# First products of both output projections moved into the last head and the last state-space group

## What was changed

In both layers the blocks k = 0 to 3 of the first column half are made earlier, for a part of the token tiles: t = 0 to 2 of 6 in layer 0 (four calls of `out0_fill`, in the last four slots), t = 0 to 2 of 4 in layer 1 (four calls of `out1_fill`, after scan steps 3 and 4 and after output chunks 0 and 1 of the last group). The loads and the splits of these blocks on ACT and DVE move into the same stretches. The output projection then begins with the token tiles left over of blocks 0 to 3. The number of products stays the same.

```diff
+    FILL0 = 4
+    FILL1 = 4
 # ACT, attention: y_load and the new y_hi (wait for the load, copy, issue load k + 1) now stand ahead of it
+                if last and s == LAST:
+                    act.wait_ge(s_g_lat_proj, GROUPS + HEADS)
+                    y_load(0)
+                    y_load(1)
+                if last and LAST < s <= LAST + FILL0:
+                    y_hi(s - LAST - 1)
...
-                        act.wait_ge(s_y_loaded[k % 2], 16 * (k // 2 + 1))
-                        A_.activation(Yhi[:, k, :], Yraw[:, k % 2, :], ACT.Copy).then_inc(s_y_hi, 1)
-                        if 1 <= k < HEADS - 1:
-                            y_load(k + 1)
+                        if k >= FILL0:
+                            y_hi(k)
 # ACT, last state-space group
+            if last:
+                act.wait_ge(s_z_weight_used, 3 * SSM_GROUPS)
+                y1_load(0)
+                y1_load(1)
             for i in range(STEPS):
...
+                if last and i in (1, 2, 4):
+                    y1_hi((0, 0, 1, 0, 2)[i])
...
+                if last and c == 0:
+                    y1_hi(3)
 # DVE
+                if last and LAST + 1 < s <= LAST + 1 + FILL0:
+                    y_lo(s - LAST - 2)
...
+                if last and i in (1, 3, 4):
+                    y1_lo((0, 0, 0, 1, 2)[i])
...
+                if c == 0 and last:
+                    y1_lo(3)
 # TensorE, layer 0
+        def out0_fill(k):
+            w = W_OUT0 + k // 2
+            tile_ready(w)
+            pe.wait_ge(s_gate_ctx, HEADS)
+            pe.wait_ge(s_gate_lat, HEADS)
+            pe.wait_ge(s_y_lo, k + 1)
...
+            for t in range(TT // 2):
+                q = slice(t * P, (t + 1) * P)
+                mm3(tok_bank[t], Yhi[:, k, q], Ylo[:, k, q], wh, wl, k == 0, False)
...
                 next_part(r, s, 1, last)
+                if last and s >= SLOTS + 2 - FILL0:
+                    out0_fill(s - (SLOTS + 2 - FILL0))
...
-                    for t in range(TT):
+                    for t in range(TT // 2 if nh == 0 and k < FILL0 else 0, TT):
 # TensorE, layer 1
                 next_part(i)
+                if last_group and i >= 3:
+                    out1_fill(i - 3)
...
                 next_part(7 + 2 * c)
+                if last_group and c < 2:
+                    out1_fill(2 + c)
...
+        def out1_fill(k):
+            tile_ready(W_OUT1 + k // 2)
+            pe.wait_ge(s_y_lo, HEADS + k + 1)
+            out1_products(k, range(LT - 1))
...
-                    for t in range(LT):
+                    for t in range(LT - 1 if nh == 0 and k < FILL1 else 0, LT):
```

More of the change, by code:

```diff
@@ L712, in _, with y_load, y_hi @@
             weight_hi(W_HEAD0 // 2 + 1, c, c, USES_HEAD0 + 2)
+        def y_load(k):
+            if k >= 2:
+                act.wait_ge(s_y_lo, k - 1)
+            act.wait_ge(s_y_stored, 16 * (k + 1) + STORED)
+            act.dma_start(Yraw[:, k % 2, :], io["y_spill"][k]).then_inc(s_y_loaded[k % 2], 16)
+        def y_hi(k):
+            act.wait_ge(s_y_loaded[k % 2], 16 * (k // 2 + 1))
+            A_.activation(Yhi[:, k, :], Yraw[:, k % 2, :], ACT.Copy).then_inc(s_y_hi, 1)
+            if 1 <= k < HEADS - 1:
+                y_load(k + 1)
+        LAST = (GROUPS - 1) * BLOCKS
         def attention(r, last):
@@ L762, in _ @@
         attention(HEADS // GROUPS - 1, True)
[L765 to L773, removed]
         def out_squares(layer, nh, t, yo, junk):
@@ L952, in cb_hi, with y1_load, y1_hi @@
             A_.activation(Mhi[:], Mf[:], ACT.Copy).then_inc(s_cb_decayed_hi, 1)
+        def y1_load(k):
+            if k >= 2:
+                act.wait_ge(s_y_lo, HEADS + k - 1)
+            act.wait_ge(s_y1_stored, 16 * (k // 2 + 1) + 16)
+            act.dma_start(Y1raw[:, k % 2, :], io["y1_spill"][k // 2, :, k % 2, :]).then_inc(s_y_loaded[k % 2], 16)
+        def y1_hi(k):
+            act.wait_ge(s_y_loaded[k % 2], 16 * (HEADS // 2 + k // 2 + 1))
+            A_.activation(Y1hi[:, k, :], Y1raw[:, k % 2, :], ACT.Copy).then_inc(s_y_hi, 1)
+            if 1 <= k < HEADS - 1:
+                y1_load(k + 1)
         def tokens_out(g, i):
@@ L1039, in _ @@
         ssd(SSM_GROUPS - 1, True)
[L1042 to L1046, removed]
         def out1_hi(i):
@@ L1051, in out1_hi @@
             A_.activation(whi[:, (W_OUT1 + i) % 2], wraw[:, i % NR], ACT.Copy).then_inc(s_weight_hi, 1)
-        act.wait_ge(s_z_weight_used, 3 * SSM_GROUPS)
-        y1_load(0)
-        y1_load(1)
         for nh in range(2):
@@ L1064, in _ @@
                             act.wait_ge(s_y1_stored, 16 * SSM_GROUPS + 16)
[L1065 to L1068, removed]
+                        if k >= FILL1:
+                            y1_hi(k)
                 if nh == 0 and c == 5:
@@ L1245, in head_tile, with y_lo @@
                                     accum_out=modp[:, hs, v:v + 1]).then_inc(s_modulation_sum, 1)
+        def y_lo(k):
+            dve.wait_ge(s_y_hi, k + 1)
+            V_.tensor_tensor(Ylo[:, k, :], Yraw[:, k % 2, :], f(Yhi[:, k, :]), ALU.subtract).then_inc(s_y_lo, 1)
+        LAST = (GROUPS - 1) * BLOCKS
         def attention(r, last):
@@ L1335, in _ @@
         dve.wait_ge(s_gate_columns, 1)
-        for k in range(HEADS):
-            dve.wait_ge(s_y_hi, k + 1)
-            V_.tensor_tensor(Ylo[:, k, :], Yraw[:, k % 2, :], f(Yhi[:, k, :]), ALU.subtract).then_inc(s_y_lo, 1)
+        for k in range(FILL0, HEADS):
+            y_lo(k)
             if k in (7, 11):
@@ L1476, in _, with y1_lo @@
                 V_.tensor_tensor(cumT[H2_:2 * H2_, :], psT[0:H2_, 0:SEQ], f(cumT[0:H2_, :]), ALU.subtract).then_inc(s_sum_rows, 1)
+        def y1_lo(k):
+            dve.wait_ge(s_y_hi, HEADS + k + 1)
+            V_.tensor_tensor(Y1lo[:, k, :], Y1raw[:, k % 2, :], f(Y1hi[:, k, :]), ALU.subtract).then_inc(s_y_lo, 1)
         def variance1(g, c):
@@ L1618, in _ @@
         ssd(SSM_GROUPS - 1, True)
-        for k in range(HEADS):
-            dve.wait_ge(s_y_hi, HEADS + k + 1)
-            V_.tensor_tensor(Y1lo[:, k, :], Y1raw[:, k % 2, :], f(Y1hi[:, k, :]), ALU.subtract).then_inc(s_y_lo, 1)
+        for k in range(FILL1, HEADS):
+            y1_lo(k)
             if k == 7:
@@ L2007, in next_part @@
             project(e, kind, part, i0, i1, w + kind, ((s_q_ctx_proj, s_g_ctx_proj), (s_q_lat_proj, s_g_lat_proj))[part][kind])
+        def out0_fill(k):
[4 more added lines that the diff above has]
+            pe.wait_ge(s_y_lo, k + 1)
+            wh = whi[:, w % 2, 4 * (k % 2):4 * (k % 2) + 4, :].rearrange("p a b -> p (a b)")
+            wl = wlo[:, w % 2, 4 * (k % 2):4 * (k % 2) + 4, :].rearrange("p a b -> p (a b)")
+            for t in range(TT // 2):
+                q = slice(t * P, (t + 1) * P)
+                mm3(tok_bank[t], Yhi[:, k, q], Ylo[:, k, q], wh, wl, k == 0, False)
         def attention(r, last):
@@ L2054, in _ @@
                         pe.wait_ge(s_y_lo, k + 1)
-                    for t in range(TT):
+                    for t in range(TT // 2 if nh == 0 and k < FILL0 else 0, TT):
                         if k == 0:
-                            if nh == 0 and t == 0:
+                            if nh == 0 and t == TT // 2:
                                 pe.wait_ge(s_y_gated, PAIRS * HEADS)
@@ L2276, in y_transposed, with out1_products @@
             last.then_inc(s_y_transposed, 1)
+        def out1_products(k, banks):
+            i = W_OUT1 + k // 2
+            wh = whi[:, i % 2, 4 * (k % 2):4 * (k % 2) + 4, :].rearrange("p a b -> p (a b)")
+            wl = wlo[:, i % 2, 4 * (k % 2):4 * (k % 2) + 4, :].rearrange("p a b -> p (a b)")
+            for t in banks:
+                q = slice(t * P, (t + 1) * P)
+                last = mm3(tok_bank[t], Y1hi[:, k, q], Y1lo[:, k, q], wh, wl, k == 0, False)
+            return last
+        def out1_fill(k):
+            tile_ready(W_OUT1 + k // 2)
+            pe.wait_ge(s_y_lo, HEADS + k + 1)
+            out1_products(k, range(LT - 1))
         group_begin(0)
```

## The computation

```python
y = jnp.concatenate([ya * jax.nn.silu(ga), yb * jax.nn.silu(gb)], axis=-1) @ w_out   # layer 0, 768 tokens
...
y = y_f + rev(y_b) + d_skip[:, None] * xs                                            # layer 1, 512 tokens
y = gated_rms_norm(y.reshape(*xs.shape[:2], D_INNER), z, norm_w)
return y @ w_out
...
x = x + gt[:, None, :] * rms_norm(y, norm_post[l])
```

## Where the time went without the edit

| | before |
|---|---|
| median of three executions | 1528.34 us (1525.8 to 1529.1) |
| the profiled execution, its own time | 1527.73 us |
| its span in the profile | 1525.8 us |
| TensorE matmul (PE) busy | 1400.5 us, 92% |
| TensorE weight load (PEld) busy | 1230.7 us, 81% |
| DVE busy | 937.5 us, 61% |
| ACT busy | 770.7 us, 51% |
| GpSimd (POOL) busy | 382.1 us, 25% |
| mean granted TensorE clock | 0.967 of full |
| chain that ended last | PE 54%, DVE 14%, issue 10%, POOL 9%, ACT 9%, DMA 3% |

### Profiler output for the unedited kernel

The page is one execution under the profiler, slowest core; times in us unless marked ns, Lnnn a source line. Parts: engine busy times, 40 slices in busy tenths (PEclk is TensorE's granted clock), DMA queues, the critical chain, the costliest instruction groups (busy, mean ns, idle before and its releaser), DMA issues.

```text
span 1525.8 us, 23386 instructions
## 1 busy us (share of the span) xinstructions
PE 1400.5 (92%) x8440; PEld 1230.7 (81%) x8440; DVE 937.5 (61%) x1664; ACT 770.7 (51%) x1568; POOL 382.1 (25%) x324
## 2 busy tenths in 40 slices
PE   4999999999999999789995899999999999996897
PEld 4888898898889889668874698988989888885675
DVE  4596656566556665635106567888778788776222
ACT  4332456455556645633216455665756566564231
POOL 0000021121111112112233242424334242333233
PEclk9999999999999999989997999999999999995899
DMA  9253112111211112134411111211211111110631
GB/s 368 73 183 139 42 63 94 52 52 52 89 61 56 52 53 77 52 134 143 147 35 69 44 57 41 69 55 55 67 43 69 41 59 51 55 69 1 216 129 55
DMA packets 37956, 124.40 MB, mean 82 GB/s; under 512 B 5392, under 2 KB 5648, under 8 KB 37904
## 3 DMA queue, kind: packets, MB, share of 16 engines
q1 hardware_dynamic: 33296, 113.21, 21.3%
q10 hardware_dynamic: 4608, 10.49, 2.1%
HBM read 109.00 MB, written 14.68 MB: 81 GB/s over the span
## 4 chain that ended last, share of the span: by engine, by line
PE 54%; DVE 14%; issue 10%; POOL 9%; ACT 9%; DMA 3%; SPq 1%; DVEq 0%; POOLq 0%; ACTq 0%
PE psL L1808 13%; PE psC L1808 5%; PE psL L2109 4%; PE psS L1793 4%; POOL xw L1771 3%; PE psS L1795 3%; PE psS L1794 3%; DMA Y1raw<-y_spill 2%; PE psT L1954 2%; POOL Hlo L1777 2%; PE psV L1793 2%; PE psV L1795 2%; PE psV L1794 2%; POOL Hlo L1778 2%; PE psL L1793 2%
## 5 line engine op out<-in xcount | busy, mean ns | idle before, releaser
L1655 POOL TENSOR_TENSOR wlo<-wraw,whi 128x1024 fp32r<-128x1024 f32 x64 | 153.1, 2391 | 511.5 <-ACT whi L597 412.9
L1808 PE MATMUL psL<-hhi,whi 128*128 128x512 f32 x304 | 124.2, 409 | 0.0
L1808 PE MATMUL psL<-hlo,whi 128*128 128x512 f32 x304 | 123.0, 405 | 0.0
L1808 PE MATMUL psL<-hhi,wlo 128*128 128x512 f32 x304 | 121.3, 399 | 0.0
L2109 PE MATMUL psL<-h1hi,whi 128*128 128x512 f32 x256 | 103.2, 403 | 0.0
L2109 PE MATMUL psL<-h1hi,wlo 128*128 128x512 f32 x256 | 101.6, 397 | 0.0
L2109 PE MATMUL psL<-h1lo,whi 128*128 128x512 f32 x256 | 101.2, 395 | 0.0
L1262 DVE TENSOR_REDUCE smax<-psS 128x1 f32<-128x256 f32 (+3 forms) x96 | 68.0, 708 | 51.9 <-PE psS L1795 51.9
L1293 DVE TENSOR_TENSOR PTlo<-psT,PThi 128x256 fp32r<-128x256 f32 (+3 forms) x96 | 68.1, 710 | 49.0 <-ACT PThi L740 47.8
L1771 POOL TENSOR_TENSOR xw<-xt,GP 128x256 f32<-128x256 f32 x80 | 67.3, 867 | 92.4 <-DVE GP L1524 51.7
L597 ACT ACTIVATE whi<-wraw 128x1024 fp32r<-128x1024 f32 x54 | 56.6, 1051 | 64.5 <-PE psV L1795 64.5
(11 more groups left out here) (415 smaller groups left out, 4564.0 us busy)
## 6 DMA issues: line engine op xcount, KB each, us to landing
wraw<-in_w_ssm SPq DMA_DIRECT2D x48, 512.0 KB, 3.2
wraw<-in_w_in SPq DMA_DIRECT2D x40, 512.0 KB, 3.9
wraw<-in_w_out SPq DMA_DIRECT2D x32, 512.0 KB, 3.8
ada<-in_w_ada SPq DMA_DIRECT2D x16, 512.0 KB, 14.4
wraw<-in_w_ada_late SPq DMA_DIRECT2D x16, 512.0 KB, 4.5
X<-in_xc SPq DMA_DIRECT2D x12, 512.0 KB, 9.8
y_spill<-Yst SPq DMA_DIRECT2D x16, 384.0 KB, 2.5
X<-y_spill ACTq DMA_DIRECT2D x16, 384.0 KB, 3.2
```

The lines of the kernel that those rows point to most:

```text
L1655: G_.tensor_tensor(wlo[:, par], wraw[:, slot], f(whi[:, par]), ALU.subtract).then_inc(s_weight_lo, 1)
L1808: last = PE_.matmul(out, a, b, start=i == 0 and not shared, stop=i == 3 * KT - 1, skip_group_check=True)
```

## Forecast, written ahead of the run

TensorE bounds most of the span, a DVE/ACT/TensorE chain the last head and group, block supply layer 1's first half. Net gains of 8 us (layer 0) and 9 us (layer 1) make 17 us less: 1511.5 us, range 1503 to 1521.

## On the chip

New time over old: 0.9859, so faster.

The kernel with the change takes 1507.06 us (median of 4, 1502.38 to 1508.83) against 1528.23 us before in the same comparison: ratio 0.9859, 95% interval 0.9834 to 0.9884, 21 us less. The span of the profiled execution is 1504.8 us, its own time 1506.69 us; mean clock 0.979 against 0.967.

The account below looks back on a forecast made before the run.

Parts of the forecast that it names:

- Layer 0, gain 12.8 us: Layer 0's projection: 36 matmuls leave it (8.5 us), the clock stays up (2.8 us), no wait for first split (about 1.5 us).
- 4.3 us for clock and start: Start of layer 0's projection: 2.8 us from full clock, about 1.5 us from not waiting for its first split.
- Layer 0, 5 us given back in the last head: Last head: four copies and subtractions of 0.9 us lengthen the ACT/DVE chain, a 2.1 us fill may overrun; 5 us lost.
- Layer 1, 12 us from four blocks out of a supply of one per 3.45 us: Layer 1's projection, first half: four early blocks save four 3.45 us steps, 13.8 us, counted as 12 for slow loads.
- Layer 1, 3 us given back in the last group: Last state-space group: 2.8 us of DVE, 2.5 us of ACT on a serial chain, 3.9 us half-clock fills; 3 us lost.
- The sum: Whole kernel: net 8 us in layer 0 plus net 9 us in layer 1, 17 us less, 1511.5 us.
- The way to the slower side: Both chains: half-clock fills and waiting copies cost 3 us apiece, eight times, 24 us; near 1532 us; chance of slower 0.04.

## Review

### Why the prediction was right

The prediction was 17 us less (1511.5 us, between 1503 and 1521); the median came out 21 us less (1507.06 us, ratio 0.9859, interval 0.9834 to 0.9884). The main cause is twofold. In layer 0, 36 matmuls left a projection bound by TensorE and run in TensorE's waits of the last head: made again behind attention, they cost 7.9 us there (71.8 against 63.9 us). In layer 1, four blocks are split ahead of a projection that had waited for splits: its first half fell from 59.0 to 51.3 us with every product still made in it. In both layers the early products also keep the clock up, which was worth 5.6 us. Taking 36 matmuls out of layer 1's projection, however, saved nothing that can be seen. Each layer's part ran alone too: layer 0's brought 8.7 us (ratio 0.9936), layer 1's 10.2 us (0.9929).

How it divides: with only the loads and splits early and every product made after, 4.6 us less (0.9969). With the early products made as well, but all made again afterwards, 5.6 us more; this kernel does more work and is faster, and its clock is higher in every execution (0.976 to 0.980 against 0.966 to 0.969). With the second making left out, which is the change (0.9859 against 0.9926), the remaining 10 us or so, of which the stages show 7.9 us in layer 0's projection.

Point by point, with times of stretches from one profiled execution each; the same code differed there by up to 1.7 us:

- Layer 0, gain 12.8 us (matmuls moved, clock, start without a wait). The first half of the projection went from 75.8 to 63.9 us, 11.9 us less. Right: with the splits early and all products after, it was 4.0 us shorter, against 4.3 us for clock and start, and the matmuls moved made the other 7.9 us, against 8.5. But the clock was not quite as reasoned. It did not take early products to lift it at the start of the projection: with early splits alone it was 1.00 in the first 22 us (0.83 before). The price was paid in the last head, which then took 61.0 instead of 55.7 us, at clock 0.86. What the early products do is to spare a part of that price.
- Layer 0, 5 us given back in the last head. The end of attention went from 55.7 to 59.3 us, 3.6 us more. Over all traces, the code of before took 55.7 and 57.2 us, that of the change 59.3, 59.2 and 57.6 us, 2.3 us more on average. The sign is right, the size was somewhat high.
- Layer 1, 12 us from four blocks out of a supply of one per 3.45 us. The first half of its projection went from 59.0 to 48.4 us, 10.6 us. The reason held: with early splits alone it already fell to 51.3 us, and TensorE's waits for splits from 8.0 to 2.0 us. The loads beside the reload of the residual cost what was feared, and more. Before, one of them was slow, that of block 3, counted from 0 (7.4 us; the prediction has it on block 2). With the change two were, those of blocks 6 and 7 (6.75 and 4.82 us; the prediction has one, on block 5).
- Layer 1, 3 us given back in the last group. This step failed, in its sign. Each early product of a block (a fill) was priced at half clock, 3.9 us, as if the clock were given. The stretch from the store of group 5 to the last group's end took 108.2 us instead of 110.1. Its code of before took 110.1 and 111.4 us in two traces, that of the change 108.2, 107.9 and 109.4 us in three, so the sign stands though the size is near the spread. With only the splits early it took 112.0 us (clock 0.60 in the last 46 us); with the early products added, 109.4 us (clock 0.83). So the early products gave back more than the splits cost, and the net was -1.9 instead of +3 us.
- The sum came out near for reasons that partly cancel. Layer 1 was 3.5 us better than predicted (5 us from the failed step, less 1.4 us that its projection fell short), layer 0 half a microsecond better. Outside the changed stretches 2.2 us ahead of them and 1.6 us behind, the other way, have causes that stay open.
- The way to the slower side, eight fills and copies at 3 us apiece, 24 us. It did not come: the two stretches with the fills took together 1.7 us more than before (3.6 more, 1.9 less). By its own terms (24 us against a gain of 21 to 25 us, from 1528.34 us) this way ended between about 1527 and 1531 us, not near 1532.

The Trainium skill says in "TensorE: Matmul & The Clock Gate", Part 1, that the clock gate has two states, 1.2 and 2.4 GHz, set by how busy TensorE has lately been. The runs agree in direction: early products added to the last group and the last head, with the code of DVE and ACT unchanged, took the mean clock there from 0.60 to 0.83 and from 0.86 to 1.00.

The Trainium skill says in "DMA: Bandwidth & Descriptors", Issuing engines are not separate DMA queues, that ScalarE's and SyncE's transfers share the same 16 DMA engines. The trace is in line with it: the load of a raw block, issued by ScalarE, took 6.75 us beside SyncE's loads of residual and weights, where the median of all such loads in that trace is 2.9 us. No run took those other loads away.

### What to carry to other kernels

Where a latency chain across engines leaves TensorE waiting just before a phase bound by TensorE, take products from that phase and put them into the waits, at places where their operands are ready; price them at the clock that they will bring, not at the one that the waits had. In a phase that is bound by the supply of operands, the early preparation is the gain, and products taken out come back as waits: 36 matmuls out of layer 0's projection shortened it by 7.9 us, the same number out of layer 1's by nothing that can be told from the spread (49.2 us with them, 48.4 and 49.6 without). To tell the parts apart, prepare early without the products, then make the products twice.

### What the runs showed that was not expected

- A kernel that does 72 matmuls more than another, and is otherwise the same, was 5.6 us faster (1516.75 against 1522.39 us). With the added ones the clock was 0.83 and 1.00 in two stretches where it had been 0.60 and 0.86.
- In the kernel before, the clock stood at 0.50 in the last group while TensorE was busy for 3.12 to 4.36 us in each 6 us from 1372 to 1390: a stage may look more than half busy and run at half clock.
- Early splits without early products lengthened the end of attention from 55.7 to 61.0 us; with early products it took 59.3, 59.2 and 57.6 us in three kernels, at the same work of DVE and ACT.
- In every kernel with a part of the change, the stretch behind layer 1's first half was 1.5 to 1.6 us longer (57.3 or 57.4 us against 55.8), with a dip of the clock in it, although the code of that stretch was not changed. The cause stays open.
